# Weight units in two halves, one activation table for logarithm and exponential, and zero products in more gaps

**Trace summary.** One profiled execution on the slowest core, in us unless ns is written; L12 is line 12 of the kernel. 1 busy time (PEld: TensorE's weight loads), 2 busy tenths in 40 slices (PEclk: granted clock), 3 DMA queues, 4 the chain that ended last, 5 costly groups with the idle time before them and its releaser, 6 DMA issues.

```text
span 2185.2 us, 35518 instructions
## 1 busy us (share of the span) xinstructions
PE 2070.7 (95%) x14668; PEld 1920.0 (88%) x14680; DVE 1431.7 (66%) x1591; ACT 1077.5 (49%) x1138; POOL 11.8 (1%) x15
## 2 busy tenths in 40 slices
PE   8999999999999999999999997988999999989997
PEld 7999998999999999998899996886888887768886
DVE  5556767565566555866555566745998587756995
ACT  5434543353455434444444454344776443646773
POOL 1000000000000000000000000000000000000000
PEclk9999999999999999999999998998999999999999
DMA  6544443344544454543355452413998242036992
GB/s 262 191 173 173 175 172 135 136 174 174 191 175 174 176 189 159 189 174 116 135 180 185 174 192 93 157 58 130 380 365 309 87 177 75 1 135 244 369 348 78
DMA packets 54093, 392.17 MB, mean 179 GB/s; under 512 B 6144, under 2 KB 6144, under 8 KB 6624
## 3 DMA queue, kind: packets, MB, share of 16 engines
q1 hardware_dynamic: 53424, 388.05, 48.1%
q0 software_dynamic: 560, 2.60, 0.3%
HBM read 389.58 MB, written 1.05 MB: 179 GB/s over the span
## 4 chain that ended last, share of the span: by engine, by line
PE 84%; DVE 8%; ACT 4%; issue 2%; DMA 1%; DVEq 1%; POOL 0%; ACTq 0%; SPq 0%
PE psa L1734 57%; PE psd L1734 17%; PE psa L1976 2%; DVE w_lo L999 2%; PE psd L1776 1%; ACT w_hi L669 1%; PE psd L1868 1%; PE psd L2002 1%; DMA arena<-p_in 1%; PE psa L1776 1%; PE psd L1985 1%; DVEq L989 1%; PE psa L1912 0%; PE psa L1936 0%; PE psa L1886 0%
## 5 line engine op out<-in xcount | busy, mean ns | idle before, releaser
L999 DVE TENSOR_TENSOR w_lo<-raw,w_hi 128x2048 fp32r<-128x2048 f32 x314 | 718.8, 2290 | 270.2 <-ACT w_hi L669 267.9
L669 ACT ACTIVATE w_hi<-raw 128x2048 fp32r<-128x2048 f32 x314 | 597.5, 1907 | 341.5 <-PE psa L1734 302.4
L1734 PE MATMUL psa<-x_hi,w_hi 128*128 128x256 f32 x1744 | 501.1, 287 | 25.8 <-DVE x_lo L1004 13.2
L1734 PE MATMUL psa<-x_lo,w_hi 128*128 128x256 f32 x1744 | 496.1, 284 | 0.0
L1734 PE MATMUL psa<-x_hi,w_lo 128*128 128x256 f32 x1744 | 496.0, 284 | 0.0
L1734 PEld LDWEIGHTS psa<-x_hi,w_hi 128*128 128x128 f32 x1744 | 337.3, 193 | 32.8 <-issue 18.1
L1734 PE MATMUL psa<-y_hi,w_hi 128*128 128x256 f32 x1136 | 324.0, 285 | 18.6 <-DVE y_lo L1004 5.9
L1734 PEld LDWEIGHTS psa<-x_lo,w_hi 128*128 128x128 f32 x1744 | 337.4, 193 | 0.4 <-issue 0.2
L1734 PEld LDWEIGHTS psa<-x_hi,w_lo 128*128 128x128 f32 x1744 | 337.3, 193 | 0.0
L1734 PE MATMUL psa<-y_lo,w_hi 128*128 128x256 f32 x1136 | 322.9, 284 | 0.0
L1734 PE MATMUL psa<-y_hi,w_lo 128*128 128x256 f32 x1136 | 322.8, 284 | 0.0
(11 more groups left out here) (394 smaller groups left out, 3037.3 us busy)
## 6 DMA issues: line engine op xcount, KB each, us to landing
raw<-weights SPq DMA_DIRECT2D x314, 1024.0 KB, 4.8
raw_y<-weights SPq DMA_DIRECT2D x36, 1024.0 KB, 5.1
x<-weights SPq DMA_DIRECT2D x18, 1024.0 KB, 5.0
h<-x_in SPq DMA_DIRECT2D x1, 1024.0 KB, 5.1
result<-h SPq DMA_DIRECT2D x1, 1024.0 KB, 3.9
sml<-smalls POOLq DMA_DIRECT2D x1, 831.0 KB, 10.1
cst<-consts POOLq DMA_DIRECT2D x1, 687.5 KB, 8.6
arena<-p_in POOLq DMA_DIRECT2D x1, 512.0 KB, 14.8
```

Source lines behind the costliest of these rows:

```text
L669: act.activation(w_hi[:, s, :], raws[r], ACT.Copy).then_inc(hi_done, 1)
L999: dve.tensor_tensor(w_lo[:, s, :], raws[r], w_hi[:, s, :], ALU.subtract).then_inc(lo_done, 1)
L1734: ins = pe.matmul(out, lhs, rhs, start=first and n == 0, stop=last and n == 2, skip_group_check=True)
```

**Old kernel.**

| what | before |
|---|---|
| time, median of 3 | 2192.73 us |
| profiled execution, its own time | 2186.98 us |
| span of that execution | 2185.2 us |
| TensorE matmul busy | 2070.7 us (95%) |
| VectorE busy | 1431.7 us (66%) |
| ScalarE busy | 1077.5 us (49%) |
| `w_lo` subtractions, 314 from the slots | 718.8 us, 2290 ns each |
| `w_hi` copies, 314 from the slots | 597.5 us, 1907 ns each |
| ScalarE table loads at lines 701 and 702 | 13 each, 1283 ns each |
| mean granted TensorE clock | 0.98 |

**Computes.**

```python
def first_block(x, p, positions, ...):
    for i in range(DEPTH):
        h = h + 0.5 * swiglu(rmsnorm(h, ffn1_norm[i]), ffn1_w_gu[i], ffn1_w_down[i])
        u = rmsnorm(h, mix_norm[i])
        b_g, c_g, v_c, q_c, kv_c, k_r, g_conv, g_mla = jnp.split(u @ w_in[i], split_pts, axis=-1)
        y_conv = short_conv_branch(b_g, c_g, v_c, conv_w[i], w_conv_out[i])
        y_mla = mla_branch(...)
        merged = jax.nn.sigmoid(g_conv) * y_conv + jax.nn.sigmoid(g_mla) * y_mla
        h = h + merged @ w_o[i]
        h = h + 0.5 * swiglu(rmsnorm(h, ffn2_norm[i]), ffn2_w_gu[i], ffn2_w_down[i])
        gate = jax.nn.sigmoid(rmsnorm(h, ple_norm[i]) @ w_ple_gate[i])
        h = h + gate * (p[i] @ w_ple_proj[i])
    return rmsnorm(h, final_norm)

def second_block(x, ...):
    for i in range(DEPTH):
        h = gla_mixer(x, ...) if i % 2 == 0 else nsa_mixer(x, ...)
        x = layer_norm(DN_ALPHA * x + h, ln_g[i, 0], ln_b[i, 0])
        f = moe_ffn(x, ...)          # 16 experts in 4 groups, two experts for each token
        x = layer_norm(DN_ALPHA * x + f, ln_g[i, 1], ln_b[i, 1])
    return x
```

**Modification.** Three things. Every unit that goes through a slot of the ring is transferred, copied and subtracted as two halves of 1024 columns, each with its own semaphore step (in the expert stages only the first three units). Before each logarithm one table set that holds both logarithm and exponential is loaded, ahead of the wait for the statistic, and the next function's table is loaded behind it or at the head of the attention. Zero products are added: 22 and 9 in the ranking, 22 behind the linear attention's statistic, 20 before and 20 after the final norm's statistic, 8 and 8 at the end of a mixing layer, and 44 for 20 at the start.

```diff
 MOE_ORDER = ([(0, 0), (0, 1)] + [(n - (part == 2), part) for n in range(1, TILES) for part in range(3)]
              + [(TILES - 1, 2)])
 RAW_X, RAW_Y = SLOTS, SLOTS + 1
+UNIT_HALVES = (slice(0, UNIT // 2), slice(UNIT // 2, UNIT))
 PI = math.pi
 
 TURN_PARTS = (6.25, 0.03125, 0.0019350051879882812, 2 * PI - 6.25 - 0.03125 - 0.0019350051879882812)
...
         inputs_in = sem("inputs_in")
         pool_ready = sem("pool_ready")
         raw_full = [sem(f"raw_full{s}") for s in range(SLOTS + 3)]
+        raw_rest = [sem(f"raw_rest{s}") for s in range(SLOTS)]
         hi_done = sem("hi_done")
         lo_done = sem("lo_done")
         unit_done = sem("unit_done")
...
 
                 s = ring[0] % SLOTS
                 ring[0] += 1
-                sp.wait_ge(lo_done, seen.more(lo_done))
-                sp.dma_start(raws[s], stream[at]).then_inc(raw_full[s], 16)
+                for c, landed in zip(UNIT_HALVES, (raw_full[s], raw_rest[s])):
+                    sp.wait_ge(lo_done, seen.more(lo_done))
+                    sp.dma_start(raw[:, s, c], stream[at, :, c]).then_inc(landed, 16)
 
             def experts(at):
 
...
                         group = sp.value_load(which_group[0:1, :], min_val=0, max_val=EG - 1)
                     if earlier:
 
-                        sp.wait_ge(lo_done, SLOTS + fetched + earlier[-1] + 1)
+                        sp.wait_ge(lo_done, 2 * (SLOTS + earlier[-1] + 1) + fetched)
                     elif r < SLOTS:
-                        sp.wait_ge(lo_done, fetched + u + 1)
+                        sp.wait_ge(lo_done, 2 * (u + 1) + fetched)
                     elif r == RAW_X:
 
                         sp.wait_ge(normed, seen.more(normed, 4))
...
 
                         sp.wait_ge(gathered, seen.more(gathered, KD + 2))
                     source = at + 3 * n + part if n < NE else group * (3 * EG) + (at + 3 * (n - NE) + part)
-                    sp.dma_start(raws[r], stream[source]).then_inc(raw_full[r], 16)
+                    if u < SLOTS:
+                        for c, landed in zip(UNIT_HALVES, (raw_full[r], raw_rest[r])):
+                            sp.dma_start(raws[r][:, c], stream[source, :, c]).then_inc(landed, 16)
+                    else:
+                        sp.dma_start(raws[r], stream[source]).then_inc(raw_full[r], 16)
                 ring[0] += len(MOE_ORDER)
-                seen.more(lo_done, len(MOE_ORDER))
+                seen.more(lo_done, 2 * len(MOE_ORDER))
 
             dense = n_units - 2 * MOE_UNITS - NSA_UNITS
             with seen.loop(sp, "units", dense // SLOTS) as i:
...
             def split_hi():
                 s = ring[0] % SLOTS
                 ring[0] += 1
-                r = moe_ring.pop(0) if moe_ring else s
-                act.wait_ge(raw_full[r], seen.more(raw_full[r], 16))
+                if moe_ring:
+                    r = moe_ring.pop(0)
+                    act.wait_ge(raw_full[r], seen.more(raw_full[r], 16))
+                    act.wait_ge(unit_done, seen.more(unit_done, tag="slot"))
+                    act.activation(w_hi[:, s, :], raws[r], ACT.Copy).then_inc(hi_done, 2)
+                    return
+                act.wait_ge(raw_full[s], seen.more(raw_full[s], 16))
 
                 act.wait_ge(unit_done, seen.more(unit_done, tag="slot"))
-                act.activation(w_hi[:, s, :], raws[r], ACT.Copy).then_inc(hi_done, 1)
+                act.activation(w_hi[:, s, UNIT_HALVES[0]], raw[:, s, UNIT_HALVES[0]], ACT.Copy).then_inc(hi_done, 1)
+                act.wait_ge(raw_rest[s], seen.more(raw_rest[s], 16))
+                act.activation(w_hi[:, s, UNIT_HALVES[1]], raw[:, s, UNIT_HALVES[1]], ACT.Copy).then_inc(hi_done, 1)
 
             def split_x(pieces, src, hi, to=0):
                 for a, b in pieces:
...
             def squares(src=h, n=KD, to=x32):
                 act.activation(to[:, 0:n, :], src[:, 0:n, :], ACT.Square).then_inc(sq_ready, 1)
 
+            def logs_and_powers():
+
+                act.preload_act_table_set("natural_log_exp_and_others")
+
             def inverse_root(mean_square, features=D, eps=EPS):
+                logs_and_powers()
                 act.wait_ge(stat_done, seen.more(stat_done))
                 step(act.activation(rstd[:], mean_square, ACT.Ln, bias=eps, scale=1.0 / features))
                 act.activation(rstd[:], rstd[:], ACT.Exp, scale=-0.5).then_inc(rstd_ready, 1)
...
                     split_hi()
                     if first:
                         inverse_root(psa[:, 3, 0:T])
+                        act.preload_act_table(ACT.Silu)
 
                     act.wait_ge(gate_scaled, seen.more(gate_scaled))
                     seen.more(unit_done, tag="result")
...
 
             def attention(items, scale, probs, probs_t, per_out):
 
+                act.preload_act_table(ACT.Exp)
                 for t in range(items + 4):
                     if t < items:
                         act.wait_ge(nmax_ready, seen.more(nmax_ready))
...
                 act.activation(sin1, trig_x[:, 0, :], ACT.Sin)
                 act.activation(cos1, trig_x[:, 1, :], ACT.Sin).then_inc(act_out, 1)
                 units(2)
+                logs_and_powers()
                 act.wait_ge(stat_done, seen.more(stat_done))
                 act.activation(rstd_low[:, 0, :], psd[:, 0, 0:T], ACT.Ln, bias=EPS, scale=1.0 / QL)
                 step(act.activation(rstd_low[:, 1, :], psd[:, 0, T:2 * T], ACT.Ln, bias=EPS, scale=1.0 / KVL))
...
 
                 split_hi()
                 inverse_root(psd[:, 3, 0:T])
+                act.preload_act_table(ACT.Sigmoid)
                 for j in range(4):
                     if j < 3:
                         split_hi()
...
 
             units(2)
 
+            logs_and_powers()
             act.wait_ge(for_act, seen.more(for_act))
             step(act.activation(gla_t, gla_z, ACT.Abs))
             step(act.activation(gla_t, gla_t, ACT.Exp, scale=-1.0))
...
             for i in range(GH):
                 act.wait_ge(pe_to_act, seen.more(pe_to_act))
                 act.activation(sq8[:, 2 * i:2 * i + 2, :], pair(i), ACT.Square).then_inc(head_squared, 1)
+            logs_and_powers()
             act.wait_ge(stat_done, seen.more(stat_done))
             step(act.activation(gla_rs, psd[:, 0:2, :].rearrange("p a (b t) -> p (a b) t", b=2), ACT.Ln,
                                 bias=LN_EPS, scale=1.0 / GDV))
...
             def split_lo():
                 s = ring[0] % SLOTS
                 ring[0] += 1
-                r = moe_ring.pop(0) if moe_ring else s
-
-                dve.wait_ge(hi_done, seen.more(hi_done))
-                dve.tensor_tensor(w_lo[:, s, :], raws[r], w_hi[:, s, :], ALU.subtract).then_inc(lo_done, 1)
+                if moe_ring:
+                    r = moe_ring.pop(0)
+                    dve.wait_ge(hi_done, seen.more(hi_done, 2))
+                    dve.tensor_tensor(w_lo[:, s, :], raws[r], w_hi[:, s, :], ALU.subtract).then_inc(lo_done, 2)
+                    return
+
+                for c in UNIT_HALVES:
+                    dve.wait_ge(hi_done, seen.more(hi_done))
+                    dve.tensor_tensor(w_lo[:, s, c], raw[:, s, c], w_hi[:, s, c], ALU.subtract).then_inc(lo_done, 1)
 
             def split_x(pieces, src, hi, lo, to=0):
                 for a, b in pieces:
...
 
 
             dve.memset(zero[:], 0.0).then_inc(for_pe, 1)
-            dve.sem_inc(lo_done, SLOTS)
+            dve.sem_inc(lo_done, 2 * SLOTS)
             dve.sem_inc(unit_done, SLOTS)
             dve.wait_ge(stream_in, 16 * 2)
 
...
         @block.tensor
         def _(pe):
             seen = Seen("pe", per_trip)
-            seen.more(lo_done, SLOTS)
+            seen.more(lo_done, 2 * SLOTS)
             ring = [0]
             pending = []
 
...
 
                 s = ring[0] % SLOTS
                 ring[0] += 1
-                pe.wait_ge(lo_done, seen.more(lo_done))
+                pe.wait_ge(lo_done, seen.more(lo_done, 2))
                 return s
 
             def settle(leave=0):
...
                                        ident[0:NE, 0:NE])
                 ins.then_inc(logits_turned, 1)
 
+                keep_warm(22, psd_of(3))
                 pe.wait_ge(group_won, seen.more(group_won))
                 n = TT * EG
                 pe.matmul(psa[:, 1, 0:n], tri, r_win, start=True, stop=False, skip_group_check=True)
...
                           skip_group_check=True).then_inc(ranked, 1)
 
                 token = (token_h, token_l)
+                keep_warm(9, psd_of(3))
                 pe.wait_ge(slots_known, seen.more(slots_known))
                 for k in range(KD):
                     if k >= 4:
...
                 pe.wait_ge(o_done, seen.more(o_done, 2))
 
             pe.wait_ge(for_pe, seen.more(for_pe))
-            keep_warm(20, psa_of(2))
+            keep_warm(44, psa_of(2))
             seen.more(norm_in, 4)
             seen.more(sq_ready)
```

(5 more changed lines are left out.)

**Forecast.** The prediction took TensorE (95% busy) to bound the kernel. About 14 us from zero products, 5 and 1 us from the table, and 4 less about 1 us from the halves made about 23 us: 2170 us, range 2157 to 2185.

**Effect.** Run time went down by 0.56%.

The kernel after takes 2178.14 us (median of four, 2177.16 to 2179.03), the one before 2191.47 us: the ratio is 0.9944, with a 95% interval of 0.9932 to 0.9956, so 0.56% faster, about 13 us of the 23 that were forecast. The profiled execution has a span of 2176.3 us against 2185.2. (The execution of before that was profiled took 2186.98 us, 4.5 us under its median, so that the two traces differ by 8.9 us only.)

A forecast was written before the change was run, and what follows sets the result against it.

The forecast's parts named there:

- the first term: Gaps around the norms and the ranking: zero products keep TensorE busy, products behind run at full clock; about 14 us.
- The table: Loads between logarithm and exponential removed: 5 us at four norms, 1 us in all before the two expert stages.
- The halves: Where TensorE waits for w_lo, subtraction starts before the whole copy ends: 4 us, less about 1 for doubled instructions.
- The strongest counter-case: Half-clock zero products outlast gaps by some 3 us at eight places, halves lengthen VectorE-bound stretches: about 2200 us; slower 0.05.

**Why the prediction was half right.**

The forecast was 2170 us, 23 us less, as a sum of three terms: 14 us from products that run at full clock because zero products fill the gap ahead of them, 5 to 6 us from table loads taken off the path, 3 us from units converted in halves. Measured were 2178.14 us, about 13 us less than the 2191.47 of the kernel before. The direction held, and each of the three mechanisms shows in the traces; the sum was too large by ten, and the time lies in the stated range, 2157 to 2185 us, because the range was wide.

**What the measured gain comes from.** TensorE waits less and runs more of its products at the full clock. Removing all the added zero products from the kernel after left 2184.53 us, 0.31% under before; the whole change is 0.56% under. So the halves and the table make about half of the gain, and the zero products the rest. None of the parts does it alone: with only the zero products the kernel took 2186.89 us, with only the table 2188.51, with only the halves 2187.9.

**The step that failed** is the first term, the 14 us "provided that the zero products end before the wait they fill". The proviso did not hold at the final norm, and the term counted what each gap would give but nothing for what zero products, or gaps left without them, would cost elsewhere. By the traces the final norm came out 3.6 us short of its forecast, the start 1.5 us, and two groups that nobody had counted 1.5 and 2.4 us (the second is told under the halves).

- Where zero products stood inside a gap, the sizes were right. Behind the output projections four groups came down by 1.5 us each (1.7 forecast), the gathers by 1.8 and 1.4 us (2 forecast).
- At the final norm the first twenty stand behind a wait of 6.5 us and not inside it. They ran 5.89 us, the statistic started more than 3 us later than its input allowed, and the stretch came out 0.8 us longer than before, where a table load less and a higher clock should have taken 2.8 us off. Issued ahead of that wait, they gave 1.6 us back.
- At the start, 24 more zero products only let TensorE reach an input transfer earlier. It waited 3.5 us there instead of 1.2, the clock fell, and 144 products then took 18.77 us instead of 17.27; with 20 zero products they took 17.27 again. The forecast gave this place nothing, and it cost 1.5 us.
- Ahead of the first layer's attention 48 products took 7.52 us instead of 6.02, at a mean granted clock of 0.79, where the kernel before has 1.00. They did so with the zero products alone and with the halves alone as well, and not with the table alone; why the clock falls there stays open.
- Behind the turns of the one-hot matrix in the expert stages, where no zero products had been put, 44 products took 11.45 and 9.82 us in the two stages, at a granted clock of 0.51 in the first, where 6.65 us do at the full clock, as one stage of before shows. Seven zero products in the wait of 1.5 us ahead of them brought both to 6.59 us and the kernel to 2171.1 us, so this gap was worth 7.0 us. It is not shown that the change made it worse: the two stages take 4.8 us more than in the trace of before, but that execution was 4.5 us under its median, and the clock fell at this place in six of eight stages of the kernels without the added zero products and in four of six of those with them.
- Behind the linear attention's norm the clock came up as forecast, but the stretch gave 1.9 us instead of 3.2: at full clock the first products catch up with VectorE, which makes the operand piece by piece (0.79 and then 0.60 us for each), and wait for it.

The Trainium skill, in TensorE: Matmul & The Clock Gate, section "What's actually happening", says that the low rate is the array's resting state and that activity lifts it, with only two levels, 1.2 and 2.4 GHz. The traces agree: the stretches of the kernel after cut where the clock changes, ahead of the overflow gather, read 1.00 before and 0.51 and 0.50 behind.

**The table.** A load of 1.28 us left the path at the layer norm ahead of the sparse attention (that stretch went from 19.96 to 18.68 us) and at the last one (15.83 to 14.5 us), as forecast. At the final norm it is gone too, but drowned by the twenty zero products. With the table alone the kernel took 2.6 us less, where 5 to 6 had been counted. Part of the saving was lost again in products behind the gaps, which no filler covered there: the 48 behind the final norm took 8.08 us instead of 7.36, and the gathers 10.27 and 10.37 instead of 9.58 and 9.13. The Trainium skill, in ScalarE: Activation LUTs, section "What ACT_TABLE_LOAD costs", gives 1283 ns for the load and as much as 2.66 us for a whole switch, with a drain behind it. The trace has the 1283 ns; of the rest it shows nothing, as 0.01 to 0.02 us lie on either side of the load in the final norm's chain of before, and the measurement decides.

**The halves.** The forecast of about 1 us for each wait that ends with a conversion held: 1.3 us behind each second feed-forward and 0.8 us behind each first one. TensorE's wait for `w_lo`, the low part of a weight unit, fell from 16.0 to 7.5 us, but 6.2 us of that lie at the start, where the added zero products fill a wait of 7.1 us and gain nothing by it, since the wait for an input transfer follows; the forecast, which began from the 16.0 us, did not set that wait apart. With the halves alone it fell to 11.7 us. What was not seen is that a shorter wait moves the next gap: in the five kernels with halved units, 36 products behind the embedding's gate of the first layer took 6.1 to 6.8 us instead of 4.4, and in the three without them the clock stayed up there. The halves alone gave 1.5 us, and no change at all lies inside the interval.

**The strongest counter-case**, zero products at half clock that outlast their gap, happened at one place, not at eight: at the final norm the twenty took 5.89 us at a mean granted clock of 0.72, and 7.41 us in the kernel with the zero products alone at 0.60. It was not enough to turn the sum.

**What to carry to other kernels.**

Put filler ahead of the wait whose time it is to use: an instruction that stands behind a wait in program order starts when the gap is over and lengthens it. When filler is added or a wait is cut, read the granted clock of every later stretch as well, since a gap that was harmless can start to cost; look for a group that takes more than its count times the price at full clock. And filler gains nothing ahead of work that leads to a fixed event such as the end of a transfer: at the start of this kernel TensorE only waited longer there, and the clock fell in the wait.

**What the hardware showed that was not expected.**

The clock fell behind a stretch in which TensorE was hardly idle. Ahead of the overflow gather it runs 20 products of 16 columns and ten transposes; in the last 2.80 us of these it was busy for 2.65, then it waited 1.3 to 1.5 us, and the next 2.90 us ran at 0.51. In the seven traces without the seven zero products this happened in ten of fourteen expert stages, so the same code can meet it or not; the traces do not say what decides. With the wait filled it happened in neither of two.

Halving a transfer did not halve its time to land, with each half waiting only for its own subtraction, so that both can be under way at once: 4.7 us for 512 KB at the median, against 4.8 us for 1024 KB in before, while the queue's share of the engines rose from 48.1% to 52.0%.
